# A late parameter load and a new order of VectorE work ahead of the RWKV heads

**Trace summary.** The page is one execution under the profiler, slowest core; times in us unless marked ns, Lnnn a source line. Parts: engine busy times, 40 slices in busy tenths (PEclk is TensorE's granted clock), DMA queues, the critical chain, the costliest instruction groups (busy, mean ns, idle before and its releaser), DMA issues.

```text
span 3293.0 us, 42673 instructions
## 1 busy us (share of the span) xinstructions
PE 3069.0 (93%) x18308; PEld 2199.1 (67%) x18308; DVE 1550.0 (47%) x1862; ACT 840.0 (26%) x927; POOL 261.0 (8%) x245
## 2 busy tenths in 40 slices
PE   7999998889999999999999999799999999999988
PEld 6787777879977743333333333288777878987776
DVE  4465643555456522222222222439985554444555
ACT  3342222434433311110111100110001334443333
POOL 2042111000000000000000000053330000000000
PEclk9999987889999899999999999899999999998899
DMA  6543211335565589999999999733333466885443
GB/s 228 155 135 98 83 54 59 103 103 174 185 216 188 181 349 425 425 425 425 425 425 425 425 425 425 296 126 115 122 121 106 148 158 154 185 177 125 107 132 139
DMA packets 214401, 722.11 MB, mean 219 GB/s; under 512 B 16122, under 2 KB 18586, under 8 KB 163644
## 3 DMA queue, kind: packets, MB, share of 16 engines
q1 hardware_dynamic: 209628, 700.12, 60.6%
q0 software_dynamic: 3216, 14.97, 1.3%
q10 hardware_dynamic: 1360, 4.19, 0.3%
HBM read 717.13 MB, written 2.10 MB: 218 GB/s over the span
## 4 chain that ended last, share of the span: by engine, by line
PE 74%; DMA 11%; DVE 10%; ACT 3%; issue 1%; POOL 1%; DVEq 0%; ACTq 0%; POOLq 0%
PE psum L137 72%; DMA t<-in_w_up 11%; DVE t L283 7%; ACT t L254 2%; PE psum L143 1%; DVE t L294 1%; DVE t L298 1%; ACT t L256 1%; DVE t L306 0%; POOL t L323 0%; POOL t L328 0%; DVE t L269 0%; DVE t L275 0%; ACT L254 0%; DVE t L302 0%
## 5 line engine op out<-in xcount | busy, mean ns | idle before, releaser
L137 PE MATMUL psum<-t,t 128*128 128x256 f32 (+9 forms) x17230 | 2967.8, 382 | 160.0 <-DVE t L283 81.4
L137 PEld LDWEIGHTS psum<-t,t 128*128 128x128 f32 (+4 forms) x17230 | 2104.0, 177 | 988.1 <-issue 591.9
L283 DVE TENSOR_TENSOR t<-t,t 128x1024 fp32r<-128x1024 f32 (+7 forms) x642 | 780.9, 1216 | 574.0 <-ACT t L254 544.7
L254 ACT ACTIVATE t<-t 128x1024 fp32r<-128x1024 f32 (+5 forms) x520 | 528.3, 1016 | 994.4 <-PE psum L137 716.3
L283 DVE TENSOR_TENSOR t<-t,psum 128x1024 f32<-128x1024 f32 (+3 forms) x265 | 246.3, 930 | 742.5 <-PE psum L137 440.7
L254 ACT ACTIVATE t<-psum 128x1024 f32<-128x1024 f32 (+5 forms) x278 | 213.5, 768 | 1413.5 <-PE psum L137 1310.2
L328 POOL TENSOR_TENSOR t<-t,t 128x1024 f32<-128x1024 f32 (+9 forms) x125 | 205.7, 1646 | 557.3 <-DVE t L283 262.5
L283 DVE TENSOR_TENSOR t<-psum,t 128x1024 f32<-128x1024 f32 (+5 forms) x125 | 100.3, 802 | 127.7 <-PE psum L137 110.7
L143 PE MATMUL psum<-t,t 128*128 128x128 f32 (+1 forms) x566 | 89.0, 298 | 39.9 <-DVE t L294 18.0
L143 PEld LDWEIGHTS psum<-t,t 128*128 128x128 f32 (+1 forms) x566 | 68.8, 152 | 77.4 <-issue 39.6
L269 DVE COPY t<-psum 128x256 f32<-128x256 f32 (+4 forms) x82 | 47.8, 582 | 113.2 <-PE psum L143 59.9
(11 more groups left out here) (65 smaller groups left out, 237.1 us busy)
## 6 DMA issues: line engine op xcount, KB each, us to landing
t<-in_w_gate SPq DMA_DIRECT2D x128, 1024.0 KB, 16.9
t<-in_w_up SPq DMA_DIRECT2D x128, 1024.0 KB, 18.5
t<-in_w_down SPq DMA_DIRECT2D x128, 1024.0 KB, 17.2
t<-in_w_in SPq DMA_DIRECT2D x160, 512.0 KB, 3.7
t<-in_w_in_odd SPq DMA_DIRECT2D x128, 512.0 KB, 5.4
t<-in_w_in_even SPq DMA_DIRECT2D x96, 512.0 KB, 3.8
t<-in_w_out SPq DMA_DIRECT2D x32, 512.0 KB, 4.5
t<-in_w_pg SPq DMA_DIRECT2D x32, 512.0 KB, 4.1
```

The source lines that it names most:

```text
L137: ins = self.e.matmul(o, l, r, start=start, stop=stop, skip_group_check=True)
L254: self.put(self.e.activation(o, i, f, scale=scale), event)
L283: self.put(self.e.tensor_tensor(o, a, b, op), event)
```

**Starting point.**

| what | value |
|---|---|
| time, median of 3 runs | 3294.91 us (3291.66 to 3300.3) |
| the profiled execution's own time | 3294.91 us |
| its span in the profile | 3293.0 us |
| TensorE matmul busy | 3069.0 us (93%) |
| VectorE busy | 1550.0 us (47%) |
| ScalarE busy | 840.0 us (26%) |
| GpSimd busy | 261.0 us (8%) |
| chain that ended last, by engine | PE 74%, DMA 11%, DVE 10%, ACT 3% |

**Computes.**

```python
r, k, v, zw, za, zg = _split(z, [R_WIDTH, R_WIDTH, R_WIDTH, DECAY_LORA, AAA_LORA, GATE_LORA])
w = -jax.nn.softplus(-(w0 + jnp.tanh(zw) @ w_w2).astype(F32)) - 0.5
decay = jnp.exp(-jnp.exp(w))
a = jax.nn.sigmoid((a0 + za @ w_a2).astype(F32))
...
kk = k * k_k.astype(F32).reshape(R_HEADS, R_HEAD)
kk = kk / jnp.maximum(jnp.sqrt(jnp.sum(kk * kk, -1, keepdims=True)), 1e-12)
k = k * (1.0 + (a - 1.0) * k_a.astype(F32).reshape(R_HEADS, R_HEAD))
y = _rwkv7_scan(r, decay, k, v, kk, a)
...
bonus = (jnp.sum(r * k * r_k.astype(F32), -1, keepdims=True) * v).reshape(bsz, seq, R_WIDTH)
```

**Modification.** The three parameter rows move to `room`, which is free only after `mub` has been read, so GpSimd issues their load after the low halves of the pieces ahead of `w_a2` and after the event `ur` 6. VectorE first copies the LoRA inputs out of PSUM and then forms the key products and sums. Its correction of the decay exponent (`rw.dec2`) comes after the bonus sums and the product `aa*kk`. ScalarE takes the exponentials half by half: `PB`, `QB`, then, after the correction, `RB`, for each half.

```diff
-        par = [RB.rearrange("p b c -> p (b c)")[:, 0:1024], RB.rearrange("p b c -> p (b c)")[:, 1024:2048],
-               at(lt_at + 1280, 1024)]
+        par = room.rearrange("p (k c) -> p k c", k=3)
...
             def rwkv():
-                def pb(k):
-                    return two(par[k], 1024)
-
-                v.wait_ge(("landed.par",))
-                v.tt(kk, k_, pb(0), ALU.mult)
-                v.tt(BB, kk, kk, ALU.mult)
-                for b in range(2):
-                    v.red(sm[:, 0, b, :], hd(BB)[:, b], ALU.add, event=("rw.ksum",))
                 v.ahead_of("rw.lo")
...
                 v.mset(loraT[64:65, 0:2, :], 1.0, event=("ur.loraT",))
+
+                def pb(k):
+                    return two(par[:, k, :], 1024)
+
+                v.wait_ge(("landed.par",))
+                v.tt(kk, k_, pb(0), ALU.mult)
+                v.tt(BB, kk, kk, ALU.mult)
+                for b in range(2):
+                    v.red(sm[:, 0, b, :], hd(BB)[:, b], ALU.add, event=("rw.ksum",))
                 v.wait_ge(("rw.knorm",))
...
                 v.stt(k_, BB, 1.0, k_, ALU.add, ALU.mult)
-                for c in range(2):
-                    ps = half(v.bank("rw.dec", c))
-                    v.wait_ge(("rw.qb", c))
-                    v.stt(ps, sig_[:, :, 512 * c:512 * c + 512], CD, ps, ALU.mult, ALU.add, event=("rw.dec2", c))
                 v.tt(BB, r_, k_, ALU.mult)
                 v.tt(BB, BB, pb(2), ALU.mult)
                 for b in range(2):
                     v.red(sm[:, 3, b, :], hd(BB)[:, b], ALU.add)
                 v.tt(BB, aa, kk, ALU.mult, event=("rw.aa",))
+                for c in range(2):
+                    ps = half(v.bank("rw.dec", c))
+                    v.wait_ge(("rw.qb", c))
+                    v.stt(ps, sig_[:, :, 512 * c:512 * c + 512], CD, ps, ALU.mult, ALU.add, event=("rw.dec2", c))
                 v.tt(PB, PB, r_, ALU.mult)
...
-                a.ahead_of("rw.dec", 1)
                 for c in range(2):
                     cs = slice(512 * c, 512 * c + 512)
                     ps = half(a.bank("rw.dec", c))
+                    a.ahead_of("rw.dec", c)
                     a.wait_ge(("rw.dec", c))
                     a.activation(PB[:, :, cs], ps, ACT.Exp)
                     a.activation(QB[:, :, cs], ps, ACT.Exp, scale=-1.0, event=("rw.qb", c))
-                for c in range(2):
                     a.wait_ge(("rw.dec2", c))
-                    a.activation(RB[:, :, 512 * c:512 * c + 512], half(a.bank("rw.dec", c)), ACT.Exp, event=("rw.rb", c))
+                    a.activation(RB[:, :, cs], ps, ACT.Exp, event=("rw.rb", c))
                     a.free("rw.dec", c)
...
-            g.load(("landed.par",), [(par[0], along("k_k")), (par[1], along("k_a")),
-                                     (par[2], I["r_k"][0].rearrange("h n -> (h n)").partition_broadcast(128))])
+            g.split_to(stream.first("w_a2") + 1)
+            g.wait_ge(("ur", 6))
+            g.load(("landed.par",), [(par[:, 0, :], along("k_k")), (par[:, 1, :], along("k_a")),
+                                     (par[:, 2, :], I["r_k"][0].rearrange("h n -> (h n)").partition_broadcast(128))])
             g.stage("rwkv")
```

**Estimate beforehand.** TensorE was taken to set the pace, fed by high halves from ScalarE and low halves from GpSimd. First wait 9.5 us, second about 2 and clock about 2 summed to +13.5 us: 3308 us, range 3298 to 3317.

**Outcome.** Slower: a run takes 0.58% more time than it did.

The changed kernel takes 3313.58 us (median of 6 runs, 3309.19 to 3323.09) where the kernel before takes 3295.15 us beside it (median of 6). The ratio is 1.0058 with a 95% interval of 1.0043 to 1.0074: it is slower, by about 18 us or 0.6%. The profiled execution took 3316.51 us, with a span of 3314.4 us.

A forecast was written before the change was run, and what follows sets the result against it.

The forecast's parts named there:

- The first wait: TensorE at the sixth weight piece: late load delays key sums, square root and halves; piece near 223.5, 9.5 us late.
- The term that was too small: Parameter load ahead of the key sums: three 512 KB broadcasts estimated at 7.5 us, from 205 to 212.5.
- The other terms: Load issue at 205; sums at 219.6; copy starts GpSimd 1.47 us later, its low half takes 2.39 us.
- The second wait: ScalarE waits for VectorE's correction between its exponentials' halves; TensorE's wait of 2.78 us grows by about 2 us.
- "two more products' worth": VectorE's work before it reaches the decay correction, for which ScalarE's exponentials wait; products put at 2.29 us each.
- The clock: TensorE after a longer, earlier gap: one more spell at granted clock 0.50, about 2 us net.
- What VectorE gained: VectorE's gain before its scaled products: off the path, so no us counted.
- The way to the other side: Load lands by 208, ScalarE's wait stays hidden, VectorE's order removes the 2.78 us wait: 3292 us; faster 0.08.

**Why the prediction was right, and where its terms were too small.**

**The main cause.** The kernel got slower (3295.15 to 3313.58 us, ratio 1.0058, 1.0043 to 1.0074) because the sums of the squared keys end some 14 us later, and ScalarE, which runs its program in order, stands at the square root that needs them, with the high halves of the next weight pieces behind it. TensorE, which ran without a break there, waits 11.02 us. That is the larger part of the 18.5 us by which the stage grew; a second wait grew by 5.1 us, and about 2.4 us more went to the clock. Two things hold the sums up, and they overlap. Counted from the transposes of the LoRA inputs, the sums ended at 3.1 us before and at 16.8 us after. With only the late load put into the kernel before they ended at 16.8 us as well, so the load is enough for the whole of it. With only the load put back early in the changed kernel they ended at 10.6 us: the products' new place behind the LoRA copies alone costs 7.5 us, which the load's later landing covers, and the load adds 6.3 us to it. With the load put back the kernel took 3307.45 us against 3293.34 us before (ratio 1.0044, 1.0030 to 1.0058), and the wait was 4.75 us.

**The direction, the chain and the place of the loss: right.** The prediction was 13.5 us more, and 18.4 us came, as all three terms of its sum were too small. It had TensorE starved through the chain load, key sums, square root, high half, low half, and a second wait that grows behind the exponentials. Both stand in the trace, and little was lost elsewhere: the stage between the LoRA transposes and those of the first heads is 18.5 us longer, of the 21.4 us between the two profiled spans.

**The first wait: 9.5 us forecast, 11.0 us measured.** Counted as the prediction counts, from the time at which TensorE took up the same piece before, the piece came 11.6 us late. The term that was too small is the load. It was put at 7.5 us for three broadcasts of 512 KB, worked out from broadcasts of 256 KB that landed in 3.7 us, two side by side. The third landed 8.4 us after its issue and 9.5 us after the first was issued, and one event covers all three, so the key products waited for `r_k` as well, though they need only `k_k`, which had landed some 3 us earlier (205.98 + 6.2 = 212.2 against 215.5). What an event of its own for `k_k` would win, no run shows. The other terms nearly cancel: the issue came 0.5 us sooner than forecast, counted from the LoRA transposes, and the sixth low half took 2.81 us in place of 2.39 us.

**The second wait: 2 us of growth forecast, 5.1 us measured.** The prediction had VectorE reach the decay correction after "two more products' worth" of work. The stretch from the first of these products to the correction holds three products and two reductions, and took 13.6 us. Two of the products ran while GpSimd made low halves. The rows of VectorE in the kernel after, and one of GpSimd beside them:

```profile
236.90 4.34 DVE L283 TENSOR_TENSOR t<-t 128x2048 f32<-128x2048 f32 x1
241.28 4.37 DVE L283 TENSOR_TENSOR t<-t,t 128x2048 f32<-128x2048 f32 x1
245.68 2.47 DVE L298 TENSOR_REDUCE t<-t 128x16 f32<-128x1024 f32 x2
248.19 2.29 DVE L283 TENSOR_TENSOR t<-t,t 128x2048 f32<-128x2048 f32 x1
250.58 1.23 DVE L294 SCALAR_TENSOR_TENSOR psum<-t,psum 128x1024 f32<-128x1024 f32 x1
```

```profile
243.66 4.21 POOL L328 TENSOR_TENSOR t<-t,t 128x1024 fp32r<-128x1024 f32 x1 [0.17 <-POOL t L328]
```

A product of 128x2048 takes 2.29 us alone and 4.34 to 4.37 us beside GpSimd; the forecast's rows have only the 2.29 us, and it does not say how it came to 2 us. ScalarE meanwhile stood 4.06 us for the first correction and 1.30 us for the second:

```profile
245.70 2.08 ACT L254 ACTIVATE t<-psum 128x1024 f32<-128x1024 f32 x2 [2.10 <-PE psum L137]
251.85 3.20 ACT L254 ACTIVATE t<-psum 128x1024 f32<-128x1024 f32 x3 [4.06 <-DVE psum L294]
256.34 1.02 ACT L254 ACTIVATE t<-psum 128x1024 f32<-128x1024 f32 x1 [1.30 <-DVE psum L294]
```

So its six exponentials took 11.7 us from the first to the end of the last, where they took 6.6 us before, and the difference is the 5.1 us. That the order alone does this was shown by putting only the correction and the exponentials into the kernel before: no first wait, the second at 8.48 us, 3300.17 us (ratio 1.0019, 1.0008 to 1.0030).

**The clock: 2 us forecast, 2.4 us of growth besides the waits.** In the kernel after, the granted clock was 0.84 in the 13 us behind the first wait, where it was 1.00 at the same work before: 2.1 us. It fits, but the size was luck: behind two other first waits, one shorter and one longer, the loss was nearly three times as large (below).

**What VectorE gained: rightly left out.** Its idle time for the exponentials ahead of its corrections fell from 11.2 to 3.3 us, and it reaches the scaled products with time to spare; TensorE is not waiting for them at the end of the stage but for ScalarE (2.76 us before, 2.70 us after), which empties PSUM banks there.

**The way to the other side**, by which the kernel would have got a little faster, was a load landing early enough that ScalarE's wait stays hidden, and an order on VectorE that removes the second wait. Even a load that has long landed leaves 3307.45 us: the order on VectorE had moved the sums as well, and the second wait grew to 8.18 us instead of going away. The prediction did not count that order as a cause of its own. The sum did not suffer from that, because the load landed after the copies and covered them.

**What to carry to other kernels.**

Where an engine runs in order, price a late event by what stands behind the wait in that engine's program: here a square root of 0.24 us held back the copies that feed TensorE, and each us of lateness past the slack became a us of TensorE (sums 13.8 us late, less 2.7 us of slack of the sixth low half, against 11.0 us of waiting; with the load put back early 7.5 us, less the same slack, against 4.75 us). Before work is put behind another wait, look at what else in the chain then comes late, whatever idle time it fills on the engine itself. And after a mechanism is found, price its steps with the rows of the same instruction beside the neighbours that it will really have.

**What the runs showed of the hardware.**

What a wait of TensorE costs in clock does not follow from the wait's length: a shorter one can cost more. In the changed kernel with two high halves moved ahead of ScalarE's wait for the sums, TensorE's first wait was 3.67 us; after it the granted clock was 0.50, the lower level of 1.2 GHz, for the 7.2 us in which TensorE worked again, and 0.59 for 6.0 us more, 6.1 us lost. In the changed kernel itself, with a wait of 11.02 us, it was 0.57 within the wait, where nothing is lost, and 0.84 in the 13 us after it, 2.1 us lost. So of the 7.8 us of waits that moving the halves took away, the stage won 3.8 us. With the load put back early the wait was 4.75 us and the clock after it 0.87 for 13 us, 1.7 us lost. With only the late load put into the kernel before, the wait was the longest, 12.58 us, and 5.7 us were lost: 0.50 for 8.1 us and 0.87 for the next 13 us.

```profile
223.90:232.00 8.10, 8.10 (x14) 3.97 (x15) 6.08 (x4) 3.32 (x4) 3.68 (x2) 0.50 0.00 0
232.00:245.00 13.00, 13.00 (x77) 11.08 (x77) 6.65 (x2) 5.32 (x6) 7.69 (x3) 0.87 0.48 154
```

In the two dear cases TensorE began again with the LoRA matmuls (`65x512` in the rows), in the two cheap ones with a weight piece (`128x256`). Whether that is the reason, no run shows.

VectorE's products and GpSimd's subtractions each took nearly twice as long side by side: 2.29 us became 4.37 us, and GpSimd's 2.40 us became 4.21 us. The Trainium skill's page "SBUF — State Buffer", section "Who interferes with whom", says that a VectorE instruction with two SBUF inputs contends with a GpSimd instruction that reads SBUF; the trace agrees, with these numbers.
